# Gate products of a recurrent block as split float32r matmuls, half a tile later

### Which function is being tuned?

```python
u = jnp.einsum('bsd,de->bse', h, w_in) + b_in
x_br = u[..., :D_RNN]
y_br = jax.nn.gelu(u[..., D_RNN:], approximate=True)
xp = jnp.pad(x_br, ((0, 0), (CONV_WIDTH - 1, 0), (0, 0)))
xc = conv_b + xp[:, 0:S] * conv_w[0]
for tap in range(1, CONV_WIDTH):
    xc = xc + xp[:, tap:tap + S] * conv_w[tap]
xb = xc.reshape(B, S, N_RG_BLOCKS, RG_BLOCK)
r = jax.nn.sigmoid(jnp.einsum('bsnc,nce->bsne', xb, w_ga) + b_ga).reshape(B, S, D_RNN)
ig = jax.nn.sigmoid(jnp.einsum('bsnc,nce->bsne', xb, w_gx) + b_gx).reshape(B, S, D_RNN)
log_a = -RG_C * r.astype(jnp.float32) * jax.nn.softplus(-a_param.astype(jnp.float32))
a = jnp.exp(log_a)
mult = jnp.sqrt(-jnp.expm1(2.0 * log_a))
b_seq = mult * (ig * xc).astype(jnp.float32)
_, hs = lax.associative_scan(combine, (a, b_seq), axis=1)
out = hs.astype(h.dtype) * y_br
return jnp.einsum('bse,ed->bsd', out, w_o) + b_o
```

### What does the change do?

The gate weights are split into float32r parts during the first MLP (ScalarE the high part, VectorE the rest), and `gw` moves to another slot. VectorE splits the two convolved blocks of each tile right after their taps, with one copy and one subtraction of 128x512. A gate product is three float32r matmuls (`mm3`). The gates of tile i - 2's blocks now run between the two halves of tile i for i = 2 and 3, and within the first half of tiles 4 and 5. Tiles 2 and 3 use `half` twice in place of `cols_by_part`. ScalarE reads the gate banks of a tile ahead of the tile's own banks.

```diff
-                    if j == 1 and k_ == 4:
+                    if j == 0 and k_ == 6:
                         for n in within:
                             gates(n)
...
         def gates(n):
-            p.wait_ge(xc_made, n + 1)
-            p.wait_ge(gatew_in, 16)
+            p.wait_ge(xc_low, n // 2 + 1)
+            p.wait_ge(gw_low, 2)
             for m, b in ((0, 6 * (1 - n % 2)), (1, 7 - 6 * (n % 2))):
                 done = fill(("gate", n, m), b)
-                PE.matmul(bank[b][:, 0:S], gw[:, m, n, :], xc[:, n, :], start=True, stop=True).then_inc(done, 1)
+                mm3(bank[b][:, 0:S], gwh[:, m, n, :], gwl[:, m, n, :], xch[:, n % 4, :], xcl[:, n % 4, :], True, True).then_inc(done, 1)
 
         cols_as_ready("rin", 0, X2, (7, 6), "mix1")
-        for i in range(1, 4):
-            cols_by_part("rin", i, X2, (2, 3) if i % 2 else (4, 5))
-            gates(2 * i - 2)
-            gates(2 * i - 1)
-        plain("rin", 4, X, (4, 5), (6, 7))
-        for i in range(5, 8):
+        cols_by_part("rin", 1, X2, (2, 3))
+        for i in range(2, 4):
+            half("rin", i, 0, X2, (4, 2)[i % 2])
+            gates(2 * i - 4)
+            gates(2 * i - 3)
+            half("rin", i, 1, X2, (5, 3)[i % 2])
+        plain("rin", 4, X, (4, 5), (4, 5))
+        plain("rin", 5, X, (2, 3), (6, 7))
+        for i in range(6, 8):
             plain("rin", i, X, (2, 3) if i % 2 else (4, 5))
...
+                if n == 0 and i in (8, 10):
+                    m_ = i // 2 - 4
+                    a.wait_ge(gatew_in, 16)
+                    ACTE.activation(gwh[:, m_, :, :], gw[:, m_, :, :], ACT.Copy).then_inc(gw_high, 1)
...
             at_tile("rin", i)
+            if i > 1:
+                gates(2 * i - 4)
+                gates(2 * i - 3)
             for n in (2 * i, 2 * i + 1):
                 second("rin", n, func=ACT.Identity, bias=gain("rec_b_in", n))
...
             to_x(i)
-            if i:
-                gates(2 * i - 2)
-                gates(2 * i - 1)
         at_tile("rin", 4)
-        gates(6)
-        gates(7)
+        gates(4)
+        gates(5)
...
         to_y(4, ACT.Identity)
+        gates(6)
+        gates(7)
...
+                if n == 0 and i in (8, 10):
+                    m_ = i // 2 - 4
+                    d.wait_ge(gw_high, m_ + 1)
+                    DVE.tensor_tensor(gwl[:, m_, :, :], gw[:, m_, :, :], gwh[:, m_, :, :].bitcast(F32), ALU.subtract).then_inc(gw_low, 1)
...
+            n = 2 * i
+            both_ = slice(n % 4, n % 4 + 2)
+            if i >= 2:
+                d.wait_ge(*full["gate", n - 3, 1])
+            d.wait_ge(xc_made, n + 2)
+            step(DVE.tensor_copy(xch[:, both_, :], xc[:, n:n + 2, :]))
+            own()
+            DVE.tensor_tensor(xcl[:, both_, :], xc[:, n:n + 2, :], xch[:, both_, :].bitcast(F32), ALU.subtract).then_inc(xc_low, 1)
```

More of the change, by code:

```diff
@@ L118, in build @@
     tap_made, xc_made, t_made = sem("tap_made"), sem("xc_made"), sem("t_made")
+    gw_high, gw_low, xc_low = sem("gw_high"), sem("gw_low"), sem("xc_low")
     gi_made, a_made, aa_made, mass_made, root_made, drive_made = (
@@ L201, in build @@
     T = slot("T", 8, [16, 256])
-    gw = slot("gw", 14, [2, NC, P])
+    gw = slot("gw", 8, [2, NC, P])
+    gwh, gwl = slot("gwh", 14, [2, NC, P], F32R), slot("gwl", 4, [2, NC, P], F32R)
+    xch, xcl = slot("xch", 11, [4, S], F32R), slot("xcl", 11, [4, S], F32R, off=4096)
     both = [place(f"both{i}", o_tmp + 2048 + 1536 * i, [384]) for i in range(2)]
```

### What does the profiler show before the change?

The page is one execution under the profiler, slowest core; times in us unless marked ns, Lnnn a source line. Parts: engine busy times, 40 slices in busy tenths (PEclk is TensorE's granted clock), DMA queues, the critical chain, the costliest instruction groups (busy, mean ns, idle before and its releaser), DMA issues.

```text
span 975.3 us, 13401 instructions
## 1 busy us (share of the span) xinstructions
PE 967.2 (99%) x5146; PEld 825.9 (85%) x5146; DVE 681.0 (70%) x1161; ACT 589.4 (60%) x1042; POOL 66.3 (7%) x80
## 2 busy tenths in 40 slices
PE   8999999999999999999999999999999999999997
PEld 6887788888888898888888888888888888988886
DVE  5777776665668789666665688778767554877564
ACT  6777765544457897655554467547876555684443
POOL 1322110000000242000000000000011000000000
PEclk9999999999999999999999999999999999999999
DMA  9753545655555445555655556455543544335551
GB/s 361 304 190 133 191 173 180 230 175 208 178 194 184 147 168 189 183 190 183 227 177 207 177 200 247 173 177 186 199 167 104 193 152 165 133 130 210 178 189 44
DMA packets 27119, 180.33 MB, mean 185 GB/s; under 512 B 2992, under 2 KB 3888, under 8 KB 6320
## 3 DMA queue, kind: packets, MB, share of 16 engines
q1 hardware_dynamic: 26336, 176.98, 50.9%
q0 software_dynamic: 288, 2.10, 0.6%
q10 hardware_dynamic: 432, 0.39, 0.1%
HBM read 178.41 MB, written 1.05 MB: 184 GB/s over the span
## 4 chain that ended last, share of the span: by engine, by line
PE 99%; DMA 1%; DVE 0%; ACT 0%; SPq 0%; issue 0%; DVEq 0%
PE bank L366 17%; PE bank L293 16%; PE bank L295 16%; PE bank L294 16%; PE bank L372 9%; PE bank L338 9%; PE bank L346 4%; PE bank L308 1%; PE bank L498 1%; PE bank L514 1%; PE bank L619 1%; PE bank L548 1%; DMA front<-in_front 1%; PE bank L309 1%; PE bank L559 1%; PE bank L434 0%
## 5 line engine op out<-in xcount | busy, mean ns | idle before, releaser
L1379 DVE TENSOR_TENSOR lo<-raw,hi 128x1024 fp32r<-128x1024 f32 x318 | 375.9, 1229 | 20.0 <-ACT hi L852 19.9
L852 ACT ACTIVATE hi<-raw 128x1024 fp32r<-128x1024 f32 x318 | 320.2, 1050 | 100.0 <-PE bank L295 98.1
L366 PE MATMUL bank<-X,hi 128*128 128x512 f32 x720 | 177.7, 391 | 0.0
L366 PEld LDWEIGHTS bank<-X,hi 128*128 128x128 f32 x720 | 134.7, 188 | 26.2
L883 ACT ACTIVATE bt<-bank 128x256 f32<-128x256 f32 x135 | 51.3, 382 | 140.1 <-PE bank L372 80.3
L1393 DVE TENSOR_TENSOR zr<-bank,bt 128x256 f32<-128x256 f32 x64 | 27.1, 424 | 108.4 <-ACT bt L883 108.4
L293 PE MATMUL bank<-hi,zh 128*128 128x512 f32 x256 | 100.0, 390 | 0.0
L295 PE MATMUL bank<-hi,zl 128*128 128x512 f32 x256 | 99.8, 390 | 0.0
L294 PE MATMUL bank<-lo,zh 128*128 128x512 f32 x256 | 99.6, 389 | 0.0
L372 PEld LDWEIGHTS bank<-X,lo 128*128 128x128 f32 x720 | 92.3, 191 | 3.5
L372 PE MATMUL bank<-X,lo 128*128 128x256 f32 x720 | 93.4, 283 | 0.0
(11 more groups left out here) (349 smaller groups left out, 1544.6 us busy)
## 6 DMA issues: line engine op xcount, KB each, us to landing
raw<-in_w SPq DMA_DIRECT2D x64, 1024.0 KB, 4.8
raw<-in_rin SPq DMA_DIRECT2D x8, 1024.0 KB, 4.8
raw<-in_wk SPq DMA_DIRECT2D x4, 1024.0 KB, 11.0
raw<-in_wq SPq DMA_DIRECT2D x4, 1024.0 KB, 9.2
raw<-in_wo SPq DMA_DIRECT2D x4, 1024.0 KB, 4.7
raw<-in_mk SPq DMA_DIRECT2D x4, 1024.0 KB, 4.7
raw<-in_mv SPq DMA_DIRECT2D x4, 1024.0 KB, 4.7
raw<-in_rout SPq DMA_DIRECT2D x4, 1024.0 KB, 4.8
```

Of the source, the lines that this page charges most:

```text
L366: return PE.matmul(bank[banks[j]][:, :], wh[:, c:c + P], x[:, k_, :, :].rearrange("p a b -> p (a b)"), start=k_ == 0, stop=j == 1 and k_ = ...
L852: ACTE.activation(hi[u_ % HIS][:, c], raw[u_ % RAW][:, c], ACT.Copy).then_inc(hi_cut, 1)
L1379: DVE.tensor_tensor(lo[u_ % RAW][:, c], raw[u_ % RAW][:, c], hi[u_ % HIS][:, c].bitcast(F32), ALU.subtract).then_inc(lo_cut, 1)
```

### How fast was the old version?

| | |
|---|---|
| time, median of 3 | 976.2 us |
| profiled execution | 976.58 us, its span 975.3 us |
| TensorE matmul (PE) | 967.2 us busy, 99% |
| VectorE (DVE) | 681.0 us busy, 70% |
| ScalarE (ACT) | 589.4 us busy, 60% |
| granted TensorE clock | 0.999 |
| chain that ended last | PE 99% of the span |

### What happened to the run time?

About level: a run takes 0.41% more time than it did.

The changed kernel takes 980.51 us (median of 6 runs, 979.5 to 981.31) against 976.35 us for the kernel before in the same runs: a ratio of 1.0041, with a 95% interval of 1.003 to 1.0052. It is slower by about 4.2 us. The profiled execution has a span of 979.3 us at a granted clock of 0.999, as before, so the clock plays no part.

What follows compares the result with a forecast made beforehand. The prediction took TensorE, busy for 99% of the span, as the bound. It summed 976.2 - 1.15 (shorter products) + 3.2 (waits on VectorE) + 0.5 (gates 6 and 7 moved) = 978.8 us, range 975.2 to 981.3.

Steps and rivals of the forecast that it cites:

- The gain: On TensorE, a gate block takes 1.44 us instead of about 1.73; four blocks give back 1.1 to 1.2 us.
- splitting the gate weights would cost nothing: In the first MLP, splitting the gate weights falls into idle time and costs nothing.
- VectorE as the slower engine: In the input projection, VectorE needs about 8.2 us a tile; TensorE waits 2.5 to 4 us in all (3.2 summed).
- the move of gates 6 and 7: Running these gates in tile 5 takes some 2 us of slack before the output projection; may add up to 1 us.

### Why was the prediction right, and which term was too small?

**The outcome.** The kernel became slower by 4.2 us (980.51 against 976.35 us), because the last gate products, gates 6 and 7, ran later, and with them a chain on ScalarE and VectorE that the output projection waits for. In the changed kernel and four variants of it the projection started 29.7 us after TensorE started these gates. They were late for two reasons of about equal weight: VectorE's split of the convolved inputs makes the low parts of the next weight tiles late, and the gates themselves were moved into tile 5. With the split left out (the gates then read parts filled once, and their values are not the reference's) the kernel took 977.76 us, with gates 6 and 7 ahead of tile 5 it took 977.72, and with both 975.37. Slower was forecast, with 978.8 us as the likeliest time and 975.2 to 981.3 as the range; the direction and the range held, and the size was too small by 1.7 us.

**The gain was right.** A block of float32 gate products took 1.73 us and its float32r successor 1.44. The prediction gave the four blocks 1.1 to 1.2 us. With both causes of loss taken away, TensorE's stretch from tile 1 of the input projection to the output projection was 56.56 us against 57.60 before: 1.04 us. That splitting the gate weights would cost nothing held too: the stretch starts no later than before (318.39 against 318.95 us).

**VectorE as the slower engine was right, in part by luck.** The prediction read from VectorE's timeline an idle time of 1.59 us in one tile, set a split of 1.2 to 1.4 us in front of the next low parts, and expected about 8.2 us a tile and 2.5 to 4 us of waits: a little in tile 3, 1 to 2 us each ahead of tiles 4 and 5. The split took 0.43 + 0.69 us, a round of VectorE 8.2 us, and TensorE sat idle for 0.29, 1.39 and 0.59 us. The idle times count from the end of a matmul, and matmuls overlap, so they understate the loss: from the last matmul of tile 3 to the first of tile 4 it is 340.17 - 338.39 = 1.78 us, where such matmuls follow each other every 0.23, so 1.55 us were lost. By the same measure 0.44 us were lost in tile 3 and 0.75 ahead of tile 5, less there than expected. With the split left out all three waits were gone and the time fell by 2.75 us, near the lower end of what was expected. The luck is in the 8.2 us. The round of 6.9 us that the forecast started from holds 1.0 us by which the taps were slow (3.56 us for 2.56); in the changed kernel the taps were not slow, but the low parts were, by 1.1 us (3.43 for 2.35). Without the split neither was, and the round took 338.10 - 332.01 = 6.1 us. The Trainium skill, "VectorE: DVE Perf Modes", section "Mode 2×_2P — use both read ports for one tensor", says that a float32 copy within SBUF can make two results per cycle and a tensor_tensor cannot; the trace agrees, with 0.43 us for the copy and 0.69 us for the subtraction of the same shape.

**The term that was too small is the move of gates 6 and 7.** The prediction gave it 0 to 1 us, 0.5 in the sum, since the first `gl` (low part of what the output projection reads) was made some 2 us before it was read. Alone it cost 2.15 us: without the split the stretch was 58.71 us with these gates inside tile 5, and 56.56 with them ahead of it. Three things were missing in the forecast. First, the slack was smaller: VectorE makes the low parts of the projection's first weight tile after that `gl`. In the kernel before their first half was ready at 374.51 + 1.21 = 375.72 us, and the projection started at 376.55; as a waiting matmul starts 0.10 us after them, 0.73 us were spare. Second, the chain was later: without the split, the exponentials behind gates 6 and 7 started 31.95 us into the stretch instead of 30.11, 1.84 us later. Third, the shorter products bring TensorE to the projection 1.04 us earlier, which takes from the slack as well. Together 1.84 + 1.04 - 0.73 = 2.15 us, as measured. TensorE meets the delay twice, in tile 7 (1.32 us for a bank that ScalarE had not emptied) and at the output projection (0.53 us). With gates 6 and 7 ahead of tile 5 and the split still in place both waits were gone, and the stretch was 58.88 us.

**The sum with measured terms.** 976.35 - 1.04 + 2.15 for the move, and 58.88 - 56.56 = 2.32 for the split with the gates ahead (3.2 in the forecast), gives 979.8. The stretch grew by 62.08 - 57.60 = 4.48 us, 1.05 more than these terms give. This is the wait ahead of tile 5 and the small gaps behind it: it takes the split to make tile 5's low parts late, and the move to leave TensorE nothing to do meanwhile and to put gates 6 and 7 behind the wait.

**The bank was not the cause.** TensorE's longest new wait but one, 1.32 us in tile 7, is for a bank. With that bank emptied earlier and nothing else changed, the wait moved to the output projection (from 0.53 to 1.59 us), and the time was 980.88 us. The order of the halves in tiles 2 and 3 costs nothing by itself either: it was still there in the run that had no wait left and took 975.37 us.

### What carries over to other kernels?

Where one engine is busy for 99% of the span, a change that shortens its work by moving work to another engine has to be priced on that engine tile by tile: 1.1 us of split per tile, placed in front of what the busy engine reads next, cost twice what the shorter products gave (2.32 against 1.04 us). Work that feeds a long chain on other engines belongs as early as its inputs allow, ahead of a wait and not behind it: three moved lines gave back 2.8 us here. And when a wait is found, ask what set the time of its releaser, since emptying the bank earlier only moved the wait. A chain can also set the time where no wait shows: look for a distance that stays the same in every variant, as the 29.7 us from gates 6 and 7 to the output projection did.

### What did the runs show of the hardware?

VectorE's low parts are sometimes slow beside GpSimd. A pair of them took 3.43 us at 338.26, where a pair takes 2.35 in quiet stretches, while GpSimd worked on `ig`, by its own timeline in the changed kernel:

```profile
337.69 2.92 POOL L2067 TENSOR_TENSOR ig<-ig,xc 128x256 f32<-128x256 f32 x2 [3.58 <-ACT ig L869]
```

In the kernel before, the taps took 3.56 us instead of 2.56 in tiles 2 and 3, beside the same work:

```profile
333.84 3.56 DVE L1594 SCALAR_TENSOR_TENSOR xc<-xbr,vec,xc 128x256 f32<-128x256 f32 x6 [0.30 <-ACT xc L1049]
```

But it is not so each time. With the split left out a pair of low parts began before GpSimd did and kept its 2.35 us, while GpSimd took 2.98 us for two operations that take 0.74 us each elsewhere (at 352.21 in the changed kernel, for one):

```profile
335.58 2.35 DVE L1392 TENSOR_TENSOR lo<-raw,hi 128x1024 fp32r<-128x1024 f32 x2
...
336.26 2.98 POOL L2062 TENSOR_TENSOR ig<-ig,xc 128x256 f32<-128x256 f32 x2 [4.22 <-ACT ig L870]
```

The pair at 328.80 in the kernel before went the same way (2.35 us, with GpSimd's two operations recorded as 3.43). So in tiles 2 and 3 the slowing of about 1 us moved from the taps to the low parts that TensorE waited for, and leaving out the split took it away as well. The Trainium skill, "GPSIMD Engine Reference", section "1. Specifications", lists the SBUF interfaces as shared with VectorE, with contention for VectorE instructions that have two SBUF inputs. The low parts and the taps both have two; the trace agrees that one of the two engines slows beside the other, and no run here shows what decides which. The half tile that each of the three waits ended on took 1.76 us instead of 1.22, so by my estimate up to 1.5 us of the 2.7 us lost there (0.44, 0.54 and 0.54) come from this slowing, which the split brought about; no run has the split without it.
